# Score matmuls of a dilated-attention layer: contraction over 64 rows against 128 rows with zeros

**Profile.** The page is one execution under the profiler, slowest core; times in us unless marked ns, Lnnn a source line. Parts: engine busy times, 40 slices in busy tenths (PEclk is TensorE's granted clock), DMA queues, the critical chain, the costliest instruction groups (busy, mean ns, idle before and its releaser), DMA issues.

```text
span 1972.5 us, 33058 instructions; the slowest of 8 cores (1958.6 to 1972.5 us)
## 1 busy us (share of the span) xinstructions
PE 1752.3 (89%) x10830; PEld 874.0 (44%) x10830; DVE 859.6 (44%) x1276; ACT 658.2 (33%) x1089; POOL 314.3 (16%) x253
## 2 busy tenths in 40 slices
PE   2786877778888894899999999989999999999999
PEld 0332333244455563455555555545444444444444
DVE  1555547657776651443334245334323233232230
ACT  2433442235455552343234225324303112121120
POOL 1433437543432410000001000000000000000000
PEclk9998989989899965899999999999999999999999
DMA  8444877844745607357456446535556665566553
GB/s 181 139 136 92 156 120 151 212 120 105 179 105 127 156 18 222 126 188 220 131 196 203 151 145 202 165 111 174 179 179 199 192 215 179 169 212 190 174 153 119
DMA packets 173875, 315.11 MB, mean 160 GB/s; under 512 B 35200, under 2 KB 79360, under 8 KB 170576
## 3 DMA queue, kind: packets, MB, share of 16 engines
q1 hardware_dynamic: 170288, 289.39, 48.0%
q0 software_dynamic: 2256, 23.25, 8.6%
q10 hardware_dynamic: 1168, 0.36, 0.1%
HBM read 291.04 MB, written 64.01 MB: 180 GB/s over the span
## 4 chain that ended last, share of the span: by engine, by line
PE 77%; DVE 7%; DMA 6%; issue 4%; SPq 3%; ACT 2%; POOL 1%; DVEq 0%; ACTq 0%; POOLq 0%
PE ps L805 23%; PE ps L814 23%; PE ps L710 9%; PE ps L751 7%; PE ps L790 6%; PE ps L775 3%; DMA arena<-fd 2%; DVE arena L928 2%; DVE arena L1013 2%; PE ps L779 2%; PE ps L781 2%; DMA poolw<-pool_w 1%; DMA arena<-xT 1%; SPq L1178 1%; PE ps L695 1%
## 5 line engine op out<-in xcount | busy, mean ns | idle before, releaser
L814 PE MATMUL ps<-arena 128*128 128x512 bf16 x2048 | 463.9, 380 | 0.0
L805 PE MATMUL ps<-arena 128*128 128x512 bf16 x2048 | 458.5, 380 | 0.0
L710 PE MATMUL ps<-arena 128*128 128x512 bf16 x1312 | 334.8, 406 | 32.7 <-DVE arena L928 19.9
L1013 DVE TENSOR_TENSOR arena<-arena 128x512 bf16<-128x512 bf16 x384 | 222.2, 589 | 263.2 <-ACT arena L881 260.8
L881 ACT ACTIVATE arena<-ps 128x512 bf16<-128x512 f32 x384 | 225.2, 594 | 246.5 <-PE ps L751 242.5
L814 PEld LDWEIGHTS ps<-arena 128*128 128x128 bf16 x2048 | 195.1, 98 | 235.9 <-issue 7.0
L805 PEld LDWEIGHTS ps<-arena 128*128 128x128 bf16 x2048 | 193.8, 98 | 233.0 <-issue 6.1
L1039 DVE TENSOR_TENSOR arena<-arena 128x512 bf16<-128x512 f32 x256 | 178.0, 695 | 270.9 <-ACT arena L912 270.9
L912 ACT ACTIVATE arena<-ps 128x512 f32<-128x512 f32 x256 | 152.9, 597 | 358.4 <-PE ps L805 355.9
L710 PEld LDWEIGHTS ps<-arena 128*128 128x128 bf16 x1312 | 129.8, 103 | 210.2 <-issue 90.5
L751 PE MATMUL ps<-arena 64*128 64x128 bf16 x1536 | 196.2, 255 | 20.9 <-DMA arena<-qsc 11.4
(11 more groups left out here) (66 smaller groups left out, 1092.5 us busy)
## 6 DMA issues: line engine op xcount, KB each, us to landing
arena<-wup_bf SPq DMA_DIRECT2D x256, 256.0 KB, 3.2
arena<-wdn_bf SPq DMA_DIRECT2D x256, 256.0 KB, 2.8
arena<-xT SPq DMA_DIRECT2D x48, 512.0 KB, 5.7
arena<-wo_bf SPq DMA_DIRECT2D x64, 256.0 KB, 3.3
arena<-xT SPq DMA_DIRECT2D x8, 2048.0 KB, 9.3
out<-arena SPq DMA_DIRECT2D x64, 256.0 KB, 2.1
arena<-vsc SPq DMA_DIRECT2D x72, 192.0 KB, 5.2
arena<-vsc SPq DMA_DIRECT2D x16, 768.0 KB, 9.7
```

Of the source, the lines that this page charges most:

```text
L710: t = e.matmul(bank(k["bank"]), lhsT=lhsT, rhs=rhs, start=kt == 0, stop=kt == 7)
L805: t = e.matmul(bank(k["bank"]), lhsT=wring[k["wt"] % NW][:, j, :], rhs=cT[:, j, :], start=j == 0, stop=j == 7)
L814: t = e.matmul(bank(k["bank"]), lhsT=wring[k["wt"] % NW][:, j, :], rhs=ffT[:, 8 * q + j, :], start=q + j == 0, stop=q == 3 and j == 7)
L1013: e.tensor_tensor(out=PT[i % 3].rearrange("p (a b) -> p a b", a=2), in0=PTr[i % 3].rearrange("p (a b) -> p a b", a=2), in1=bass.AP(tab.ten ...
```

**Timings so far.**

- time, median of 3 runs: 1976.59 us (1976.15 to 2209.68)
- profiled execution, its own time: 1974.09 us
- span of the slowest core in it: 1972.5 us (cores 1958.6 to 1972.5)
- TensorE matmul (PE) busy: 1752.3 us (89%)
- TensorE weight load (PEld) busy: 874.0 us (44%)
- VectorE / ScalarE / GpSimd busy: 859.6 / 658.2 / 314.3 us
- score matmuls L751, 1536 of them: 196.2 us busy, mean 255 ns, first 414.7, last 1384.7 us
- mean granted clock of the slowest core: 0.943
- chain that ended last: PE 77%, DVE 7%, DMA 6%, issue 4%

**Computes.**

```python
DILATED_PATTERNS = ((128, 1), (512, 4), (2048, 16))   # 8 heads of 64 channels, SEQ 8192, BATCH 4
qh = rms_norm(split(q), q_norm_g) * (HEAD_DIM ** -0.5)
kh = rms_norm(split(k), k_norm_g)
# per pattern, qb: blocks of 128 queries, kb: previous and own block of 128 keys
scores = jnp.einsum('bhrnqd,bhrnkd->bhrnqk', qb, kb)
scores = jnp.where(mask, scores + bias, NEG_INF)
m = jnp.max(scores, axis=-1, keepdims=True)
p = jnp.exp(scores - m)
l = jnp.sum(p, axis=-1, keepdims=True)
acc = jnp.einsum('bhrnqk,bhrnkd->bhrnqd', p, vb)
# the three patterns are combined, weighted by their denominators
...
h = h + jnp.einsum('bse,ed->bsd', mixed, w_out)
c = rms_norm(h, mlp_norm_g)
ff = jnp.square(jax.nn.relu(jnp.einsum('bsd,df->bsf', c, w_up)))
h = h + jnp.einsum('bsf,fd->bsd', ff, w_down)
```

**Patch.** Each of the two query buffers now belongs to one head of the pair. It has 128 rows; the rows of the other head are set to zero once, and a load fills only the 64 rows of its own head. The score matmuls take all 128 rows of the shared key tile and of this buffer; the rows of the other head meet zeros. Queries are loaded head by head into that one buffer, and no longer pair by pair into two in turn.

```diff
@@ pair_loads
     out = [(kl_free, "KL", dict(c=c, j=j, slot=pi % 2, use=pi // 2, free=kl_free))]
+    for hh in range(2):
+        H = 2 * pi + hh
+        fr = 24 * (H - 1) if pi else 0
+        out.append((fr, "QL", dict(c=c, j=j, hh=hh, free=fr)))
@@ emit_load
     if kind == "KL":
-        P.bump("kl%d" % k["slot"], 32)
+        P.bump("kl%d" % k["slot"], 16)
+        k["stores"] = {n: P.total[n] for n in ("zst0", "zst1", "zst2")}
+    elif kind == "QL":
+        P.bump("ql%d" % k["hh"], 16)
         k["stores"] = {n: P.total[n] for n in ("zst0", "zst1", "zst2")}
@@ pe, score step
-                ew.wait_ge(S["kl%d" % (pi % 2)], 32 * (pi // 2 + 1))
-                K, q = Kr[pi % 2], qr[pi % 2]
+                ew.wait_ge(S["kl%d" % (pi % 2)], 16 * (pi // 2 + 1))
+                ew.wait_ge(S["ql%d" % hh], 16 * (pi + 1))
+                K, q = Kr[pi % 2], qr[hh]
...
-                        lhsT = kcols(kt[64 * hh:64 * hh + 64, :], p, r, kn % nb)
-                        rhs = qcols(q[64 * hh:64 * hh + 64, :], p, r, n)
+                        lhsT = kcols(kt, p, r, kn % nb)
+                        rhs = qcols(q, p, r, n)
@@ dve
+            elif kind == "TM" and k["pw"] == 0 and k["hg"] == 1:
+                ew.wait_ge(S["fd_st"], 16)
+                e.memset(qr[0][64:128, :], 0.0).then_inc(S["q_zero"], 1)
+                e.memset(qr[1][0:64, :], 0.0).then_inc(S["q_zero"], 1)
@@ sp, loads
-                e.dma_start(out=qr[slot], in_=qsc[j, :, (c - 1) * CH:c * CH]).then_inc(S["kl%d" % slot], 16)
+            elif kind == "QL":
+                c, j, hh = k["c"], k["j"], k["hh"]
+                ew.wait_ge(S["t_exp"], 12)
+                ew.wait_ge(S["q_zero"], 2)
+                for n, v in k["stores"].items():
+                    ew.wait_ge(S[n], v)
+                if k["free"]:
+                    ew.wait_ge(S["sc"], k["free"])
+                e.dma_start(out=qr[hh][64 * hh:64 * hh + 64, :],
+                            in_=qsc[j, 64 * hh:64 * hh + 64, (c - 1) * CH:c * CH]).then_inc(S["ql%d" % hh], 16)
```

More of the change, by code:

```diff
@@ L650, in build @@
     names = sorted(set(P.total) | {"ld_act", "ld_pool", "eps", "gq", "hvc", "v_ones",
-                                   "wl0", "wl1", "wl2", "wl3"})
+                                   "wl0", "wl1", "wl2", "wl3", "q_zero"})
     S = {n: nc.alloc_semaphore(name=n) for n in names}
```

**Outcome.** New time over old: 0.9696, so faster.

The changed kernel takes 1916.22 us (median of 4 runs, 1915.34 to 1919.01) where the kernel before takes 1977.07 us: a ratio of 0.9696, 95% interval 0.9677 to 0.9715, or some 60 us less. Now and then an execution of any 8-core kernel here is disturbed and takes 2125 to 2216 us (the 2209.68 of the table before is one); such runs are left out of every ratio.

The account below looks back on a forecast made before the run. The prediction took TensorE to bound the kernel where the change acts, fully in the second chunk and with some waiting in the first. Its sum was 1976 - 40 - 24 + 1 = 1913 us, range 1885 to 1955.

Parts of the forecast that it names:

- The main cause: Around each group of four 64-row score matmuls, the array empties whenever the row count changes; 128 rows close both gaps.
- The size: Each score unit, in both attention chunks: entering the 64-row form costs about 0.10 us, leaving about as much, 0.21 us summed.
- its 40 us: Second attention chunk: 192 units at 0.21 us each, with TensorE full, take 40 us off the path.
- The premise: Second attention chunk: TensorE is full, read from 200.00 of 200.00 us busy in the stretch 1000 to 1200.
- The first chunk: First attention chunk, 192 units: part of the freed time turns into waits for ScalarE and VectorE, leaving 24 us gained.
- The guessed share: First attention chunk: 60% of the freed time is taken as gain, 24 us.
- The additions: Two memsets on VectorE and eight more DMA issues for the queries: 1 us at most added.
- The rival: Score matmuls: gaps from strided operands remain, or exponentials pace first chunk, 1956 us; within 2%, chance 0.22.

**Why the prediction was right.**

It said 1913 us, 1885 to 1955, and the time is 1916.22. Point by point, for a reader who starts here:

**The main cause.** Each unit of attention sent four 64-row score matmuls into a stream of otherwise 128-row matmuls. TensorE loses about 0.11 us at each change between the two, whatever number of matmuls lies between: twice for each unit, 384 units (half of them in each attention chunk). With all four score matmuls back on 64 rows and nothing else undone, the gain was gone (ratio to before 0.9989). With only one of the four on 64 rows, so the same number of changes, the second chunk lasted 627.0 us where it lasts 627.7 before and 586.2 after. With the rows alternating, so twice the changes, it lasted 669.9. That is a cost for each change and not for each 64-row matmul.

The same is seen more sharply in the second to the seventh head of the second chunk, 144 units in which the profile shows no wait of TensorE and a granted clock of 1.00 (medians of the 8 cores). They take 439.5 us after the change, 471.1 before, 471.1 with all four on 64 rows, 471.4 with one of four, and 507.2 with alternating rows: 0.11 to 0.12 us for each change. By start distances, going to 64 rows costs 0.10 us, and going back 0.10, 0.12 and 0.13 us behind score groups whose keys have stride 1, 4 and 16. Within a 64-row group with keys at stride 1 or 4 the third and the fourth matmul start 0.056 us after the one ahead, as with 128 rows, so the 64-row form is not slow by itself.

The Trainium skill states the cause, in "TensorEngine Tiling (Array Packing)", Key Properties: "Changing tiling mode (not just tile) drains the TensorE". The runs agree with that rule: the weight load behind a change starts together with its own matmul (4 to 5 ns ahead), where the load of a like group without a change starts 54 ns ahead, and the price here is about 0.11 us. What the trace shows is this late load and the gap; that the array is empty meanwhile it does not show.

**The size.** The prediction read 0.21 us for each unit from the start times of a few groups: 0.10 us on the way in, 0.11 on the way out. The second chunk gives 41.5 us over 192 units, 0.216 us each, so its 40 us were right. The premise, TensorE full in the whole chunk, did not hold in its first head: there TensorE waited 36 us before and 39 after (medians), most of it for the transfer that feeds the output projection. Core 5, before and after (us in total, times, longest):

```profile
PE ps L790 <- DMA arena<-mixs: 17.7, 1, 17.7
...
PE ps L798 <- DMA arena<-mixs: 24.7, 1, 24.7
```

That head became 4.7 us shorter all the same, near the 5 that its 24 units cost in changes; its waits grew by 3 us while its granted clock went from 0.67 to 0.73, and what each of these is worth no run separated.

**The first chunk.** The prediction took 60% of the same 40 us, 24 us, and the chunk gave 20.4. Here a term was mis-sized and another left out. Waits of TensorE, core 5, from the first scores to the end of the chunk's work (the instruction that waited, what it waited for, us in total, times, longest; scores are L751 before and L759 after, values L779 and then L783 and L787, the exponential L881 and then L889, the table multiplication L1013 and then L1025); before:

```profile
PE ps L779 <- DVE arena L1013: 10.4, 9, 3.3
PE ps L751 <- ACT arena L881: 8.4, 14, 1.1
```

and after:

```profile
PE ps L759 <- ACT arena L889: 18.2, 30, 1.4
PE ps L787 <- DVE arena L1025: 17.7, 22, 3.4
PE ps L783 <- DVE arena L1025: 8.6, 6, 3.3
```

In these views TensorE's waits sum to 42.6 us before and to 67.7 after. So of the 41.5 us that the changes of rows cost, 25 turned into waits, most of them for the exponential and the table multiplication, as the prediction said of a part, but 60% of it and not 40%. What is left, 16.5 us, is less than the 20.4 measured; the prediction had no term for the clock, which also went up at the chunk's end (last section).

Cut by heads (medians of the 8 cores), the two errors show apart. The first seven heads give 10.5 us of the 36 that their changes cost, so 29% came back there and not 60%. The eighth head alone gives 7.9 us (29.7 to 21.8), more than the 5 that its changes cost; it is where the granted clock went from 0.50 to 1.00. What follows it gives the last 2.0 us. The guessed share was near the mark by luck, because the two errors cancel.

**The additions.** The prediction counted the two memsets and the eight more query loads as 1 us at most. Each of the two memsets took 1.765 us on VectorE, at 191 and 193 us, far ahead of the first scores at 410. With the new loads and memsets but 64-row scores the kernel ran as before (ratio 0.9989, 0.9970 to 1.0007), so their cost is within 0.3%. The query loads, 256 KB instead of 512, never held a head up: the one wait for queries is at the start of the second chunk, 9.1 to 11.4 us on the eight cores after and 8.1 to 11.7 before.

**The rival.** The case against had the gaps come from strided operands, and stay. The strides did not change, and the gaps went. Or the first chunk gives nothing, because the exponentials pace it, and the time is 1956 us: it gave 20.4 us and the time is 1916.22, though the waits above took back most of what its first seven heads could have given.

**What to carry to other kernels.**

Where short matmuls on 64 rows are mixed with matmuls on 128 rows, count the changes between the two, not the matmuls: here each cost about 0.11 us, as much as two matmuls of 128 columns. If the other rows of one operand can be zeros, contracting over all 128 cost TensorE nothing here (0.22 us for four matmuls of 128 columns, as for one of 512), and where TensorE is the bound the whole sum comes back; where other engines were close behind, more than half of it turned into waits. The sign to look for is a group whose distance to the next is longer than its columns explain, while neighbours with one row count follow each other without a gap.

**What the runs showed of the hardware that was not expected.**

TensorE's clock stayed higher with the change, at the end of the first chunk, where the projection work has run out and only attention is left. Busy time by stretch on core 5 (stretch and its length, busy us and instructions of PE, PEld, DVE, ACT and POOL, then granted clock, DMA share, GB/s); before:

```profile
710.00:720.00 10.00, 9.34 (x86) 6.48 (x84) 4.40 (x11) 5.92 (x10) 0.00 (x0) 0.50 0.01 2
...
730.00:740.00 10.00, 10.00 (x76) 6.25 (x75) 5.88 (x11) 7.26 (x13) 1.27 (x1) 0.50 0.04 13
```

with only the last score matmul on 64 rows:

```profile
710.00:720.00 10.00, 9.38 (x77) 6.75 (x78) 6.04 (x14) 6.73 (x13) 0.05 (x1) 0.66 0.06 16
...
730.00:740.00 10.00, 8.66 (x121) 6.35 (x117) 6.36 (x13) 8.35 (x15) 1.28 (x1) 1.00 0.01 5
```

and after:

```profile
700.00:710.00 10.00, 9.22 (x172) 8.43 (x172) 4.78 (x12) 6.36 (x12) 0.00 (x0) 1.00 0.01 2
710.00:720.00 10.00, 7.46 (x107) 5.76 (x103) 6.94 (x14) 8.68 (x17) 1.55 (x2) 1.00 0.04 15
```

Before, the clock sat at 0.50, its 1.2 GHz level, with TensorE busy 93 to 100% of these slices; after, at 1.00 with 75 to 92%. Over the 30 us from 690 the eight cores had a clock of 0.50 to 0.69 before, 0.61 to 0.78 with all scores on 64 rows, 0.83 to 0.94 with one of four on 64 rows, and 0.97 to 1.00 after.

The eighth head of the chunk, 24 units, tells it by runs (medians of the 8 cores). With all four score matmuls on 64 rows it took 29.7 us at clock 0.50, in the kernel before as in both runs that had this form; with two of four, alternating, 35.5 us at 0.50; with one of four 25.4 us at 0.87; with none 21.8 us at 1.00. One of four and four of four change rows equally often, so the 4.4 us between them in this head are not a matter of changes. The whole first chunk is 5 to 8 us shorter with one of four (337.7 us against 342.8, 343.6 and 345.7 in the three kernels with all four). So more score matmuls on 128 rows go with a higher clock and a shorter first chunk. That the clock makes these 5 to 8 us is argued and not shown, as is why it stays up: no run held the clock fixed.

One pattern costs more, apart from the rows. After the change, score groups of the patterns with stride 1 and 4 take 0.22 us, but this one belongs to the pattern with stride 16 (PE, after):

```profile
1039.81 0.66 PE L759 MATMUL ps<-arena 128*128 128x128 bf16 x4
1040.28 1.91 PE L822 MATMUL ps<-arena 128*128 128x512 bf16 x8
```

It takes 0.47 us, and a like group before took 0.61:

```profile
919.91 0.68 PE L751 MATMUL ps<-arena 64*128 64x128 bf16 x4
920.52 3.63 PE L814 MATMUL ps<-arena 128*128 128x512 bf16 x16
```

The change of rows was 0.14 of it, and the rest is still there. In this pattern the keys have stride 16 and the queries stride 4. Keys at stride 4, in the middle pattern, cost nothing after the change; which of the two other strides makes the difference no run separated.
